# A three-layer mixer on one core: openings of several tiles, an earlier turn of two results, x in four transfers, and a store by two engines

## Chip, cores and metric

One core of a Trainium2 chip. The metric is the device time of one execution in microseconds. Three runs of the kernel before took 2793.35, 2796.71 and 2798.49 us; the median is 2796.71.

## What is computed

x has 512 rows of 1024 numbers, float32. A first layer normalises x, multiplies it with a wide matrix, and gives the parts of the product to four mixers, which are then gated, summed and multiplied with an output matrix. Two further layers, conditioned by a vector c, follow. Shortened from the reference:

```python
h = rmsnorm(x, norm_gain)
proj = h @ w_in
ys = (gated_deltanet(...), spatial_gating(...), rwkv7_time_mix(...), native_sparse_attention(...))
gates = jnp.split(jax.nn.sigmoid(merge), N_MIXERS, axis=-1)
mixed = sum(gates[i] * (ys[i] @ w_branch[i]) for i in range(4))
x = x + mixed @ w_out
for l in range(2):
    mod = (silu(c) @ ada_w[l] + ada_b[l])
    shift_m, scale_m, gate_m, shift_f, scale_f, gate_f = jnp.split(mod, 6, axis=-1)
    h = rms_norm(x, norm_mix_g[l]) * (1.0 + scale_m) + shift_m
    proj = h @ w_in[l]
    ...
    y = (g_a * (oa @ w_branch_a[l]) + g_b * (ob @ w_branch_b[l])) @ w_out[l]
    x = x + gate_m * y
    h = rms_norm(x, norm_mlp_g[l]) * (1.0 + scale_f) + shift_f
    x = x + gate_f * (jnp.square(jax.nn.relu(h @ w_mlp_up[l])) @ w_mlp_down[l])
return x
```

## The kernel before

The kernel is a row of stages, each a block in which every engine has its own program; a stage ends when all engines are through, and the next begins some 0.3 us later. x is held turned (`xT`, features on the partitions) as eight rows k of 128 features by 512 tokens. A matrix product is three TensorE products: both operands are cut into a high part (rounded, by ScalarE, "hi") and a low part (the rest, by DVE, "lo"), and hi x hi, lo x hi and hi x lo are added up in one of eight banks. A tile is one bank's worth: 8 k times 3 products of 128x128 by 512 columns.

Weights come through a ring of three slots (`Weights`, `feed` at L271 on SP's queue). For the first projection and the layers' input matrices each chunk is cut in four pieces (`split_hi` L219, `split_lo` L225). Every engine works its list strictly in order; waits are on counters that other engines raise.

The stages that the change touches:

- `load` (L966 on): one transfer brings x, TensorE turns it into eight banks, DVE copies them to `xT` (L1002). ScalarE issues the parameters' transfers, SP issues x and then the first weights.
- `rms`: a stage of its own. ScalarE squares eight rows (L1040), DVE adds them (L1061), TensorE multiplies the sum with ones (L1051), DVE takes the mean, ScalarE the root as Ln and Exp (L1045, L1046). Weight pieces of the first chunk are cut beside it.
- `first_projection`: DVE scales the rows (`Normalisation.vector_row`, L383), ScalarE makes hi, DVE makes lo (`vector_and_second`: two rows ahead, then lo and row in turns), and TensorE waits for `h_split` k by k in its first tile (L1185). The first chunk holds four tiles. `Squares` and `Normalisation.sums` (L351), `mean`, `root` do the same in the layers, where the squares are taken in the stage before.
- `operands` (L1898 on): DVE makes the matrices of the two recurrences, TensorE turns them into two banks each (`turn_out`, L1917), ScalarE copies the banks out (`features`, L1987). In the end B, A, R and K, and behind them the results of attention and gating (L1970, copies L2033).
- `merge` is a `gated_sum` over `split_products`. It cuts its operands in pieces of four k. DVE first scales all eight rows (`norm.vector`), then for each piece: a step of the guest (`Modulation`, which multiplies the layers' conditioning weights on DVE from its own transfers of 1 MB, issued by ScalarE when the stage begins), the lo of the weights, and the lo of x for four k.
- `queries_keys` (L2775): 16 tiles in three banks. Tile n + 3 waits until tile n is copied and squared (L2799, L2801); DVE then sums, scales and rotates; TensorE turns tile n - 2 (`turn`, L2786) behind tile n; the copy of tile n waits for the turn of tile n - 3.
- `mlp` (L3300): 64 tiles. `split(t)` cuts the weights of tile t into one of two buffers; ScalarE (L3205) and DVE (L3242) do it, and both wait until tile t - 2 is through. The first MLP has a guest too.
- `store`: TensorE turns `xT` back into eight banks, DVE copies each (L3328), SP sends out 512 KB for each pair.

The lines that set the order in the MLP's loop, for ScalarE:

```python
for t, (r, way, c) in enumerate(tiles):
    if t + 1 < N:
        split(t + 1)
    if guest:
        guest.scalar(act, t)
    if way == "up":
        act.wait_ge(*pe_done.at(t + 1))
```

Of the kernel before, what the change touches and what calls it, by code (L numbers as in the profile page):

```python
# [15 lines left out]
ACT = mybir.ActivationFunctionType  # L16
# [5 lines left out]
P = 128  # L22
# [314 lines left out]
class Normalisation:  # L337
# [4 lines left out]
    def __init__(self, kernel, gain, shift, rs, dst, squares=None, first_mean=None):  # L342
# [3 lines left out]
        self.squares, self.first_mean = squares, first_mean  # L346
# [33 lines left out]
    def vector_row(self, dve, k):  # L380
        if k == 0 and self.squares is not None:
            dve.wait_ge(*self.kernel.root_done.at(1))
# [467 lines left out]
class Kernel:  # L850
    def __init__(self, nc, arrays, out):
# [31 lines left out]
        self.x_landed = Signal(nc, "x_landed")  # L883
        self.mm_done = Signal(nc, "mm_done")
# [79 lines left out]
    def load(self):  # L964
# [3 lines left out]
        rows = self.take(2, P)  # L968

        with nc.Block() as block:  # L970
# [36 lines left out]
            def _(act):  # L1007
                for name, n in PAR_ROWS:
# [14 lines left out]


    def rms(self, name, gain, rs):


        nc = self.nc
        keep = self.top
        sq, total = self.take(ND, T), self.take(T)  # L1030
        self.norm = Normalisation(self, gain, None, rs, self.hT)
        pieces = PIECES_OF_CHUNK
        self.act_ready.order_of([("square", k) for k in range(ND)] + ["root"])
        self.dve_ready.order_of(["total", "mean"])
        with nc.Block() as block:
            @block.scalar
            def _(act):
                act.preload_act_table_set(LN_AND_EXP)
                for k in range(ND):
                    act.activation(sq[:, k, :], self.xT[:, k, :], ACT.Square).then_inc(*self.act_ready.step(("square", k)))  # L1040
                for _ in range(pieces):
                    self.w.split_hi(act)
                seq = self.order(act, self.act_order)
                act.wait_ge(*self.dve_ready.after("mean"))
                seq(act.activation(rs, rs, ACT.Ln))  # L1045
# [2343 lines left out]
```

## Time and profile before

| | |
|---|---|
| median of three runs | 2796.71 us |
| the profiled execution's own time | 2806.41 us |
| its span | 2804.7 us |
| TensorE busy | 2584.9 us, 92% |
| VectorE (DVE) busy | 1627.1 us, 58% |
| ScalarE (ACT) busy | 1056.1 us, 38% |
| mean granted TensorE clock | 0.952 |

The profile is of one execution. Its views: the page with sums over the span, windows (busy time of each engine between two times, and the clock that TensorE was granted, 1.00 being 2.4 GHz and 0.50 being 1.2 GHz), and the timeline (start, length, engine, line, what is written from what, and in brackets the idle time ahead and what ended it). PEld is TensorE's load of the stationary operand, which runs beside PE. A product's length in a row is longer than its step, since products overlap in the array: steps are counted from start to start.

### The profile page before, as it was taken

Reading aid. Unit: us, or ns where it says so; the run is one execution under the profiler, and the core shown is the slowest. Engines: PE = TensorE matmul, PEld = TensorE weight load, DVE = VectorE, ACT = ScalarE, POOL = GpSimd, SP = SyncE. Lnnn points to the kernel's source line nnn. Section 1 sums busy time; section 2 is a strip of 40 time slices with the busy share of each in tenths; the row PEclk is TensorE's granted clock in tenths of the full one; section 3 lists DMA queues with packets and bytes.
Section 4 is the critical chain, followed back from the end, with each engine's and each line's share of the span. In section 5 each row is a group of like instructions: output and inputs, shape, how many; then the busy total and the mean of one; then the engine's idle time right before and its main releaser. Section 6 shows DMA issues by size and latency. Waiting matters only on the chain. (4 is left out here: it accounts for less than half of the span.)

```text
span 2804.7 us, 37803 instructions
## 1 busy us (share of the span) xinstructions
PE 2584.9 (92%) x14861; PEld 2061.8 (74%) x14861; DVE 1627.1 (58%) x3102; ACT 1056.1 (38%) x2170; POOL 22.1 (1%) x68
## 2 busy tenths in 40 slices
PE   6998687899989999889989999898999899899999
PEld 4886577688767668767768888687577677688887
DVE  5645666887665686343477775563873533544444
ACT  3235422433455365442332222353653522422221
POOL 0001000000000000000000000000000000000000
PEclk8997898899989999999999999899999999899999
DMA  4220110576312201303335553121003032223220
GB/s 152 80 60 1 35 35 3 187 219 199 124 60 65 90 1 46 81 25 98 108 136 192 196 192 108 60 91 60 31 16 87 26 94 90 89 90 113 98 91 30
DMA packets 212218, 249.42 MB, mean 89 GB/s; under 512 B 13551, under 2 KB 125898, under 8 KB 212042
## 3 DMA queue, kind: packets, MB, share of 16 engines
q1 hardware_dynamic: 185504, 195.87, 21.8%
q10 hardware_dynamic: 26538, 51.14, 5.3%
q8 instruction: 119, 1.95, 0.3%
q14 instruction: 57, 0.47, 0.1%
HBM read 243.57 MB, written 2.10 MB: 88 GB/s over the span
## 5 line engine op out<-in xcount | busy, mean ns | idle before, releaser
L2558 ACT ACTIVATE weights_hi<-weight_ring 128x512 fp32r<-128x512 f32 (+1 forms) x240 | 143.8, 603 | 402.2 <-PE bank L2614 374.5
L2580 DVE TENSOR_TENSOR weights_lo<-weight_ring,weights_hi 128x512 fp32r<-128x512 f32 (+1 forms) x240 | 155.5, 652 | 223.4 <-ACT weights_hi L2558 223.3
L3205 ACT ACTIVATE weights_hi<-weight_ring 128x1024 fp32r<-128x1024 f32 x128 | 135.3, 1057 | 257.1 <-PE bank L3300 255.8
L2614 PE MATMUL bank<-h_hi,weights_hi 128*128 128x512 f32 x512 | 208.9, 408 | 14.8 <-DVE h_lo L2580 8.5
L3300 PE MATMUL bank<-h_hi,weights_hi 128*128 128x512 f32 x512 | 203.1, 397 | 13.2 <-DVE h_lo L422 12.3
L2614 PE MATMUL bank<-h_lo,weights_hi 128*128 128x512 f32 x512 | 204.4, 399 | 0.0
L3300 PE MATMUL bank<-h_lo,weights_hi 128*128 128x512 f32 x512 | 203.5, 397 | 0.0
L2775 PE MATMUL bank<-chunk_hi,h_hi 128*128 128x512 f32 x448 | 185.6, 414 | 18.1 <-DVE h_lo L422 15.5
L2614 PE MATMUL bank<-h_hi,weights_lo 128*128 128x512 f32 x512 | 202.0, 395 | 0.0
L3300 PE MATMUL bank<-h_hi,weights_lo 128*128 128x512 f32 x512 | 200.8, 392 | 0.0
L3300 PE MATMUL bank<-hidden_hi,weights_hi 128*128 128x512 f32 x512 | 199.4, 389 | 0.0
L3300 PE MATMUL bank<-hidden_hi,weights_lo 128*128 128x512 f32 x512 | 199.3, 389 | 0.0
L3300 PE MATMUL bank<-hidden_lo,weights_hi 128*128 128x512 f32 x512 | 199.2, 389 | 0.0
L2775 PE MATMUL bank<-weight_ring_lo,h_hi 128*128 128x512 f32 x448 | 179.8, 401 | 0.0
L2775 PE MATMUL bank<-chunk_hi,h_lo 128*128 128x512 f32 x448 | 179.7, 401 | 0.0
L3242 DVE TENSOR_TENSOR weights_lo<-weight_ring,weights_hi 128x1024 fp32r<-128x1024 f32 x128 | 156.4, 1222 | 20.1 <-ACT weights_hi L3205 20.0
L2614 PE MATMUL bank<-hidden_hi,weights_hi 128*128 128x512 f32 x384 | 151.9, 396 | 12.0 <-DVE hidden_lo L2580 12.0
L2614 PE MATMUL bank<-hidden_lo,weights_hi 128*128 128x512 f32 x384 | 151.4, 394 | 0.0
L2614 PE MATMUL bank<-hidden_hi,weights_lo 128*128 128x512 f32 x384 | 151.0, 393 | 0.0
L1484 PE MATMUL bank<-arena 128*128 128x128 f32 (+1 forms) x984 | 136.5, 284 | 6.6 <-ACT arena L1555 6.4
L1484 PEld LDWEIGHTS bank<-arena 128*128 128x128 f32 (+1 forms) x984 | 123.0, 196 | 16.4 <-ACT arena L1555 14.7
L3226 ACT ACTIVATE arena<-bank 128x512 f32<-128x512 f32 x64 | 38.4, 599 | 255.4 <-PE bank L3300 255.4
(495 smaller groups left out, 5407.5 us busy)
## 6 DMA issues: line engine op xcount, KB each, us to landing
arena<-in_ada_w ACTq DMA_DIRECT2D x48, 1024.0 KB, 5.2
weight_ring<-in_w_in SPq DMA_DIRECT2D x21, 2048.0 KB, 8.1
weight_ring<-in_w_in SPq DMA_DIRECT2D x65, 512.0 KB, 5.3
weight_ring<-in_w_mlp_up SPq DMA_DIRECT2D x16, 2048.0 KB, 9.2
weight_ring<-in_w_mlp_down SPq DMA_DIRECT2D x16, 2048.0 KB, 7.9
weight_ring<-in_w_out SPq DMA_DIRECT2D x6, 2048.0 KB, 7.9
weight_ring<-in_w_in SPq DMA_DIRECT2D x10, 1024.0 KB, 8.3
weight_ring<-in_w_branch_a SPq DMA_DIRECT2D x16, 512.0 KB, 6.4
```

The lines of the kernel that those rows point to most:

```text
L1484: ins = pe.matmul(self.bank[O_BANK + g % 2][:, lo:hi], turned[0:k, n % 2, b * P:(b + 1) * P], v, start=b == 0, stop=b == len(u["values"]) - 1)
L2558: act.activation(hi, src, ACT.Copy).then_inc(*hi_done.one())
L2580: dve.tensor_tensor(lo, src, hi.bitcast(F32), ALU.subtract).then_inc(*lo_done.one())
L2614: ins = pe.matmul(out, ws[a_][:, n % PIECES, k - k0, :], tile["x"][b_][:, k, :], start=k + a_ + b_ == 0, stop=last[n] and k == k1 - 1 and ...
L2775: ins = pe.matmul(self.bank[n % 3][:, 0:width], h[a_][:, k, i * P:(i + 1) * P], w[b_][:, k, :], start=k + a_ + b_ == 0, stop=k == ND - 1 a ...
L3205: act.activation(ws[0][:, t % 2], src[t // 4][:, :, c % 4 * P:c % 4 * P + P], ACT.Copy)\
L3226: act.activation(relu[:, c % 2, :], self.bank[t % NB][:], ACT.Relu).then_inc(*relu_done.one())
L3242: dve.tensor_tensor(ws[1][:, t % 2], src[t // 4][:, :, c % 4 * P:c % 4 * P + P], ws[0][:, t % 2].bitcast(F32), ALU.subtract).then_inc(*lo_ ...
L3300: ins = pe.matmul(self.bank[t % NB][:], ws[a_][:, t % 2, k, :], x[b_][:, k, :], start=k + a_ + b_ == 0, stop=k == ND - 1 and a_ == 1)
```

## The change

It has six parts. x comes in four transfers of 256 columns each, and TensorE turns two rows k per transfer. The squares and their sums are taken in `load`, beside the copies; the stage `rms` is gone, and product with ones, mean and root open the first projection, with the first chunk's pieces cut beside. In the first projection the four tiles of the first chunk are multiplied together, k by k. In `queries_keys`, where it normalises, the first three tiles are, and the turn of a tile comes behind the third tile after it. In the MLP the first two tiles are; their weights are cut ahead of the rows. In `operands` the two results are turned and copied ahead of B, A, R and K, in other banks. In `merge` DVE scales four rows, cuts the first piece, and then scales the other four. In `store` ScalarE copies every second bank, and each half is sent as soon as it is copied.

```diff
@@ load
+        PARTS = 4
+        width = D // PARTS
+        squares = Squares(self)
...
-                pe.wait_ge(*self.x_landed.all_of_stage(16))
                 for k in range(ND):
+                    if k % (ND // PARTS) == 0:
+                        pe.wait_ge(*self.x_parts[k * PARTS // ND].at(16))
...
                     dve.tensor_copy(self.xT[:, k, :], self.bank[k][:]).then_inc(*self.evac_dve.one())
+                    if k >= 2:
+                        squares.add(dve, k - 1)
+                squares.add(dve, ND - 1)
...
+                act.preload_act_table_set(LN_AND_EXP)
+                for k in range(ND):
+                    act.wait_ge(*self.evac_dve.at(k + 1))
+                    squares.square(act, k, self.xT[:, k, :])
...
-                sp.dma_start(x_tm, a["x"][0].rearrange("(i p) d -> p i d", p=P)).then_inc(*self.x_landed.dma())
+                for j in range(PARTS):
+                    cols = slice(j * width, (j + 1) * width)
+                    sp.dma_start(x_tm[:, :, cols], a["x"][0].rearrange("(i p) d -> p i d", p=P)[:, :, cols])\
+                      .then_inc(*self.x_parts[j].dma())
...
-    def rms(self, name, gain, rs):
...
@@ first_projection, tensor
+                norm.sums(pe)
...
+                for k in range(ND):
+                    pe.wait_ge(*h_split.at(k + 1))
+                    self.w.wait_parts(pe, ("p1", name), k)
+                    for t in range(opening):
+                        lo = tiles[t][3]
+                        for a_, b_ in ((0, 0), (1, 0), (0, 1)):
+                            ins = pe.matmul(self.bank[t][:], w[b_][:, k, lo:lo + P], h[a_][:, k, :], start=k + a_ + b_ == 0,
+                                            stop=k == ND - 1 and b_ == 1)
...
@@ first_projection, scalar
+                self.w.split_hi(act)
+                norm.root(act)
                 for k in range(ND):
+                    if k % 2 == 0 and k < ND - 2:
+                        self.w.split_hi(act)
                     norm.first_part(act, h[0][:, k, :], k).then_inc(*h_first.one())
...
@@ first_projection, vector
-                norm.vector_and_second(dve, second)
+                def piece(k):
+
+                    if k in (2, 4, 6):
+                        self.w.split_lo(dve)
+                norm.mean(dve)
+                self.w.split_lo(dve)
+                norm.vector_and_second(dve, second, piece)
...
@@ operands, tensor
+                for name, before, y, b0 in (("nsa", ("F", "q_in"), self.y_nsa, 2), ("gating", "rk", self.y_sg, 4)):
...
+                for name, before, b0 in (("B", "nsa", 2), ("A", "gating", 4), ("R", "rr", 6), ("K", "rv", 0)):
+                    pe.wait_ge(*act_done.after(before))
+                    pe.wait_ge(*dve_done.after(name))
+                    turn_out(name, b0)
...
@@ split_products, vector
-                if norm is not None:
-                    norm.vector(dve)
+                for k in range(ND // 2 if norm is not None else 0):
+                    norm.vector_row(dve, k)
...
+                    for k in range(ND // 2, ND if norm is not None and n == 0 else 0):
+                        norm.vector_row(dve, k)
...
@@ queries_keys, tensor
+                def opening():
...
+                        for i in range(3):
+                            for a_, b_ in ((0, 0), (1, 0), (0, 1)):
+                                ins = pe.matmul(self.bank[i][:, 0:width], h[a_][:, k, i * P:(i + 1) * P], w[b_][:, k, :],
+                                                start=k + a_ + b_ == 0, stop=k == ND - 1 and b_ == 1)
...
-                steps((0, project), (2, turn), beside=lambda step: guest.tensor(pe, step))
+                if norm is None:
+                    steps((0, project), (2, turn), beside=lambda step: guest.tensor(pe, step))
+                else:
+                    opening()
+                    steps((0, lambda n, c, i: project(n, c, i) if n >= 3 else None), (3, turn))
...
@@ mlp, scalar (vector alike: split(0), mean, split(1))
                 split(0)
+                split(1)
                 self.norm.root(act)
...
                 for t, (r, way, c) in enumerate(tiles):
-                    if t + 1 < N:
+                    if t and t + 1 < N:
                         split(t + 1)
...
@@ mlp, tensor
+                for k in range(ND):
+                    pe.wait_ge(*lo_done.at(k + 3))
+                    for t in range(2):
+                        for a_, b_ in ((0, 0), (0, 1), (1, 0)):
+                            ins = pe.matmul(self.bank[t][:], ws[a_][:, t, k, :], hs[b_][:, k, :], start=k + a_ + b_ == 0,
+                                            stop=k == ND - 1 and a_ == 1)
+                        if k == ND - 1:
+                            ins.then_inc(*pe_done.one())
...
@@ store
+            @block.scalar
+            def _(act):
+                for n in range(1, 8, 2):
+                    act.wait_ge(*self.mm_done.at(n + 1))
+                    act.activation(y[:, n // 2, 512:], self.bank[n][:], ACT.Copy).then_inc(*self.evac_act.one())
...
+                    for half, done in enumerate((self.evac_dve, self.evac_act)):
+                        cols = slice(half * 512, half * 512 + 512)
+                        sp.wait_ge(*done.at(i + 1))
+                        sp.dma_start(out[i][:, cols], y[:, i, cols]).then_inc(*self.stored.dma())
```

## Rows read from the trace of the kernel before

**Rows 1.** The page, busy time and share of each engine over the span:
```profile
PE 2584.9 (92%) x14861; PEld 2061.8 (74%) x14861; DVE 1627.1 (58%) x3102; ACT 1056.1 (38%) x2170; POOL 22.1 (1%) x68
```

**Rows 2.** Windows: length, busy by engine (count), granted clock, DMA share, GB/s:
```profile
31.98:40.47 8.49, 7.96 (x24) 5.38 (x25) 8.49 (x13) 5.33 (x9) 0.00 (x0) 0.77 0.00 1
40.47:57.11 16.64, 16.64 (x73) 13.51 (x72) 5.59 (x7) 1.64 (x2) 0.00 (x0) 1.00 0.00 1
504.34:506.47 2.13, 2.13 (x6) 1.65 (x5) 2.13 (x5) 0.00 (x0) 0.00 (x0) 0.50 0.00 0
793.50:818.60 25.10, 22.66 (x72) 16.22 (x73) 17.01 (x26) 10.90 (x18) 0.00 (x0) 0.72 0.00 1
1428.81:1444.11 15.30, 13.85 (x48) 9.28 (x48) 13.16 (x20) 6.65 (x10) 0.00 (x0) 0.90 0.40 140
1802.69:1828.30 25.61, 23.17 (x72) 16.57 (x73) 17.00 (x26) 9.75 (x16) 0.00 (x0) 0.71 0.02 8
2440.46:2455.04 14.58, 14.10 (x48) 9.95 (x49) 11.88 (x17) 6.12 (x8) 0.00 (x0) 0.82 0.01 1
```

**Rows 3.** Timeline of the start, all engines: start us, length us, engine, line:
```profile
10.31 0.69 DVE L1002 COPY xT<-bank 128x512 f32<-128x512 f32 x1 [10.31 <-PE bank L986]
...
19.46 4.33 DVE L1061 TENSOR_TENSOR arena<-arena 128x512 f32<-128x512 f32 x6
...
23.84 2.07 PE L1051 MATMUL bank<-arena,ones 128*128 128x512 f32 x2 [9.41 <-DVE arena L1061]
...
27.36 0.63 ACT L1046 ACTIVATE arena<-arena 128x512 f32<-128x512 f32 x1
...
31.98 0.79 PE L1185 MATMUL bank<-first_h_hi,first_chunk_hi 128*128 128x512 f32 x1 [6.07 <-DVE h_lo L421]
```

**Rows 4.** DMA from 0 to 60 us: rate in 40 slices, and issues to landing:
```profile
GB/s 0 74 360 407 395 397 409 399 389 354 349 349 348 376 388 390 283 0 0 0 0 0 0 0 5 0 0 0 11 0 0 0 0 0 0 0 0 0 14 265
...
arena<-in_x SPq DMA_DIRECT2D x1, 2048.0 KB, 8.2
```

**Rows 5.** Timeline of ScalarE, end of the root in layer 1:
```profile
1799.23 0.63 ACT L371 ACTIVATE scratch<-scratch 128x512 f32<-128x512 f32 x1
```

**Rows 6.** Timeline of TensorE and ScalarE, end of the operands stage:
```profile
333.88 1.94 PE L1917 MATMUL bank<-ident,weight_ring 128*128 128x128 f32 x8 [16.42 <-DVE weight_ring L2108]
...
340.23 1.91 PE L1970 MATMUL bank<-ident,arena 128*128 128x128 f32 x16
...
335.86 1.03 ACT L1987 ACTIVATE arena<-bank 128x1024 f32<-128x1024 f32 x1 [8.79 <-PE bank L1917]
...
341.35 1.93 ACT L2033 ACTIVATE arena<-bank 128x1024 f32<-128x1024 f32 x2
```

**Rows 7.** Timeline of DVE at merge's start, and a window behind it:
```profile
495.63 5.39 DVE L383 SCALAR_TENSOR_TENSOR hT<-xT,par,arena 128x512 f32<-128x512 f32 x8 [1.48 <-PEq L2467]
501.53 0.48 DVE L479 TENSOR_SCALAR arena<-arena,cond 128x512 f32<-128x512 f32 x1 [0.51 <-DMA arena<-in_ada_w]
...
503.36:531.36 28.00, 27.98 (x113) 22.42 (x114) 27.93 (x48) 12.32 (x23) 0.00 (x0) 0.94 0.52 160
```

**Rows 8.** Timeline of TensorE, behind the third tile of queries and keys:
```profile
818.64 0.60 PE L2786 MATMUL bank<-ident,arena 128*128 128x128 f32 x4
```

**Rows 9.** Timeline of ScalarE and DVE, second MLP, after its first tile:
```profile
2449.37 0.60 ACT L3226 ACTIVATE arena<-bank 128x512 f32<-128x512 f32 x1 [1.39 <-PE bank L3300]
...
2450.00 0.69 DVE L3263 TENSOR_TENSOR arena<-arena 128x512 f32<-128x512 f32 x1 [0.60 <-ACT arena L3226]
...
2451.80 1.22 DVE L3242 TENSOR_TENSOR weights_lo<-weight_ring,weights_hi 128x1024 fp32r<-128x1024 f32 x1
```

**Rows 10.** Timeline of TensorE, two products with ones after idle time:
```profile
1421.80 2.04 PE L351 MATMUL bank<-arena,ones 128*128 128x512 f32 x2 [2.50 <-PEq L2536]
...
1796.36 1.25 PE L351 MATMUL bank<-arena,ones 128*128 128x512 f32 x2 [2.90 <-PEq L3194]
```

**Rows 11.** Timeline of DVE, the store:
```profile
2795.87 4.87 DVE L3328 COPY arena<-bank 128x512 f32<-128x512 f32 x8 [0.98 <-PE bank L3320]
```

More of the change, by code:

```diff
@@ L380, in vector_row @@
     def vector_row(self, dve, k):
-        if k == 0 and self.squares is not None:
+        if k == 0 and self.open:
             dve.wait_ge(*self.kernel.root_done.at(1))
@@ L883, in __init__ @@
         self.x_landed = Signal(nc, "x_landed")
+        self.x_parts = [Signal(nc, f"x_part_landed_{j}") for j in range(4)]
         self.mm_done = Signal(nc, "mm_done")
@@ L1022, in load @@
         self.end_stage("load")
-    def rms(self, name, gain, rs):
[L1028 to L1045, printed above, removed]
-                act.activation(rs, rs, ACT.Exp, scale=-0.5).then_inc(*self.act_ready.step("root"))
-            @block.tensor
-            def _(pe):
-                pe.wait_ge(*self.dve_ready.after("total"))
-                pe.matmul(self.bank[0][:], self.ones[:], total, start=True, stop=True).then_inc(*self.mm_done.one())
-            @block.vector
-            def _(dve):
-                seq = self.order(dve, self.dve_order)
-                dve.wait_ge(*self.act_ready.after(("square", 1)))
-                ins = dve.tensor_tensor(total, sq[:, 0, :], sq[:, 1, :], ALU.add)
-                for k in range(2, ND):
-                    seq(ins)
-                    dve.wait_ge(*self.act_ready.after(("square", k)))
-                    ins = dve.tensor_tensor(total, total, sq[:, k, :], ALU.add)
-                ins.then_inc(*self.dve_ready.step("total"))
-                for _ in range(pieces // 2):
-                    self.w.split_lo(dve)
-                dve.wait_ge(*self.mm_done.at(1))
-                dve.tensor_scalar(rs, self.bank[0][:], 1.0 / D, EPS, ALU.mult, ALU.add)\
-                   .then_inc(*self.dve_ready.step("mean"))
-                for _ in range(pieces - pieces // 2):
-                    self.w.split_lo(dve)
-            @block.sync
-            def _(sp):
-                self.w.feed(sp)
-        self.top = keep
-        self.end_stage(name)
@@ L1078, in first_projection @@
+        return squares
     def first_projection(self):
@@ L1167, in _ @@
             def _(pe):
+                norm.sums(pe)
+                name = tiles[0][0]
+                opening = last.index(True) + 1
+                w = self.w.parts(("p1", name))
+                assert opening <= NB and all(tile[1] == "features" for tile in tiles[:opening])
+                for k in range(ND):
[7 more added lines that the diff above has]
+                        if k == ND - 1:
+                            ins.then_inc(*self.mm_done.one())
+                self.w.release(self.mm_done)
                 for t, (name, kind, i, lo, n) in enumerate(tiles):
+                    if t < opening:
+                        continue
                     key = ("p1", name)
@@ L2034, in _ @@
                        .then_inc(*act_done.step(name))
+                for name, b0 in (("B", 2), ("A", 4), ("R", 6), ("K", 0)):
+                    features(name, b0)
             @block.vector
@@ L2748, in queries_keys, with steps @@
         h, h_first, h_split = self.split_h, self.shifted, self.pool_ready
-        def steps(*stages, beside):
+        def steps(*stages, beside=None):
             for step in range(max(N + max(lag for lag, _ in stages), guest.LAST if guest else 0)):
@@ L2768, in project @@
                     for k in range(ND):
-                        if norm is not None and n == 0:
-                            pe.wait_ge(*h_split.at(k + 1))
                         if i == 0:
```

59 lines of the change are left out of this document (30 added, 29 removed).

## The prediction

> **What bounds the kernel now.** I read the page first: TensorE is busy 92% of the span [rows 1], so only stretches in which it waits or runs slowly can give much. Then I asked for windows of the places that the diff touches. The two rates come out there: 72 products of 512 columns in 16.64 us, so 0.231 us each at the full clock (2.4 GHz), and five steps in 2.13 us, so 0.426 us each at the lower one (1.2 GHz) [rows 2]. The same rows give the openings, that is a stage's first tiles, whose operand comes k by k from DVE. The tile of the first projection takes 8.49 us where 24 products at full clock are 5.5; the first three tiles of each layer's queries and keys take 25.10 and 25.61 us where 72 products are 16.6; the first two tiles of each MLP take 15.30 and 14.58 us where 48 are 11.1 [rows 2]. A granted clock of 0.77 over 8.49 us means 0.46 of it, 3.9 us, at the lower level; the MLPs give 3.1 and 5.2 us by the same sum. I take 4 us for a dense opening: it costs 4 x (1 - 0.231/0.426) = 1.8 us.
>
> The timeline of the start shows a chain with no TensorE work: copies of x, then squares and sums after all copies, then the product with ones, the root, and the first product only at 31.98 [rows 3]. The time ahead of and behind the profiled span is the run's 2806.4 less 2804.7, 1.7 us. The profiled execution is 9.7 us above the median shown (2796.7); I subtract the sum from either.
>
> **Start and first projection.** Removed: a stage of its own in which six sums ran from 19.46 to 23.79, behind squares that began only after all copies [rows 3]. x landed 8.2 us after issue; the queue moved about 400 GB/s in that stretch [rows 4], so 2 MB are 5.2 us and the remaining 3.0 us are lead and tail. A quarter (1.3 us of data) should land 4.3 us after issue, at 5.1, the last between 9.0 and 9.7: the stretch of weights with the narrowest rows moved at 348 to 354 GB/s [rows 4], and the quarters have narrow rows too. The first copy began 1.3 us after landing, so now at 6.4. DVE's queue then holds 8 copies of 0.69 and 7 sums of 0.72 (4.33/6) [rows 3], 10.6 us, and the parameters' copy, 0.4: to 17.4, later than the last quarter plus its own work, so DVE bounds this and the extra issues on SP are hidden. Weight issues behind them on SP move by some 1.5 us, under cover of that work. ScalarE's squares and its table load run beside. With 0.3 us for the stage boundary the product with ones starts at 17.7, not 23.84. From there to the end of the root took 4.15 us [rows 3], and in layer 1, where this same interleaved opening already stands, root's end to first product took 2.83 (1799.86 to 1802.69) [rows 2, 5]: first product at 24.7 instead of 31.98, -7.3. Four tiles together are 96 x 0.231 + 1.8 = 24.0 us; now tile 0 to tile 3 take 8.49 + 16.64 = 25.1: -1.1. Each k feeds 12 products, 2.8 us, more than DVE's 1.1 us per k (8.49/8) with a cut of weights, 1.2 us, on top of some, so TensorE no longer starves. **-8.4.** The next chunk's pieces, all cut at once behind the rows, have the rest of the opening as cover.
>
> **Operands.** Today attention's and gating's 16 transposes come last (340.23) and their two copies of ScalarE, 1.93 us, end the stage [rows 6]. Ahead of the last matrices TensorE idles 16.42 us and ScalarE 8.79 us [rows 6], so the moved work is hidden; K's copy ends the stage next. **-1.9.** B, now queued behind the moved steps on both engines, would be late only if they took more than that idle time. No DMA moves with them.
>
> **Merge.** DVE scales eight rows in 5.39 us, then must wait 0.51 for the first adaptive weights, which land at about 501.5, whatever DVE does [rows 7]. Its queue has this guest step ahead of the first split. So cutting the rows after the fourth lets DVE idle 3.2 us, the first product starts no earlier, and rows 4 to 7 (4 x 0.67 us) now stand behind it on DVE, which was busy 27.9 of the 28 us that follow [rows 7] and can't catch up: **+2.7**, bounds 0 and 2.7.
>
> **Queries and keys, twice.** 72 products at full clock plus 1.8 are 18.4 us against 25.1 and 25.6: -6.7 and -7.2. Added: three tiles end together and DVE and ScalarE work them off one by one, so the first turn, put behind the fourth tile, waits some 0.4 us for its scaling; bounds 0 and one tile, 5.6. At the end of the stage one more turn (busy 0.60 us [rows 8], of which I take 0.4 as its step) stands ahead of the last copy. So +0.8 each. **-12.3** for both.
>
> **MLPs, twice.** Two tiles together are 48 x 0.231 + 1.8 = 12.9 us. But their weights fill both split buffers. The third tile's weights can be cut only when tile 0 is done, now 0.5 us before the opening ends, and in both queues that cut stands behind tile 0's relu and squaring. In layer 1 relu to DVE takes 0.63 us, DVE's three steps 1.80, the cut 1.22 [rows 9]: 3.7 us from relu's start, so TensorE pauses 3.2 us. Sum 16.1 against 15.3 and 14.6: +0.8 and +1.5, **+2.3**. Then the clock. After an idle 2.50 us two products with ones took 2.04 us, the low rate; after 2.90 us another two took 1.25 [rows 10]. So the pause costs 0 or 1.8 us more; I take 1.0 each, **+2.0**. The Trainium skill, "TensorE: Matmul & The Clock Gate", section "Why this matters for your kernels", warns that idle gaps between bursts of products send the clock down; by that rule both pauses cost 1.8 and the whole sum below would be 1.6 us less gain. The rows here go both ways.
>
> **Store.** DVE's eight copies take 4.87 us [rows 11], 0.6 each; transfers follow the first pair. With halves the first issue comes one copy, 0.6 us, earlier; after that 2 MB of data bound the end. Eight issues instead of four are some 4 us on SP, about the same as the data. **-0.6**, bounds -1.5 and +1.
>
> Sum: -8.4 - 1.9 + 2.7 - 12.3 + 2.3 + 2.0 - 0.6 = **-16.2 us**, 0.6%. The profiled execution becomes 2790.2, the median 2780.5.
>
> **Rivals.**
> A: all parts do what they mean to. Merge's adaptive weights land early enough and the MLPs' third tile is not late; without +2.7, +2.3 and +2.0 the sum is -23.2: 2773.5. Against it: the DMA wait and the order of both queues. Chance 0.12.
> B: each quarter of x pays its own start. Four times 4.3 us land the last at 18.0; then 1.3 us and four steps of DVE and the parameters end the load at 22.4, not 17.4: -11.2, 2785.5. Against it: transfers issued together stream without a hole for 20 us [rows 4]. Chance 0.06. The Trainium skill, "DMA: Bandwidth & Descriptors", section "Bandwidth", has the rule to batch transfers to 1 MiB and more, and a fixed 2.0 us for each; estimated from its formula, four quarters in series need 12.8 us, and the sum would be some 0.7 us less gain.
> C: the joint end of tiles chokes DVE and ScalarE. If TensorE waits 2 us more in each of four such openings, -8.2: 2788.5. For it: in order queues and double buffers; against it: DVE was busy 58% and ScalarE 38% of the span [rows 1], so both can catch up. Chance 0.15.
> D, the other side: the dense openings run at the low clock to their end. Then 96, 144 and 96 products at 0.426 cost 16.9, 24.6 and 15.0 us more than taken: +40, 2837. It outweighs the gain from about 11 us of low clock in each opening, against 4. Against it: in all five the clock rose before the end although products were spaced [rows 2]. Chance 0.03.
> The change not reaching the path: were the first projection's gain given back by weights not yet landed, 2789; chance 0.02, since all weights issued at the start have landed when the rate falls to 0 at 25.5 us [rows 4], and the second chunk is needed at 48.
>
> **Chances and range.** Forecast 0.62. About 0.2%, 5.6 us, is what can be told from no change: above 2791.1 lie the upper end of C and of the forecast's own spread (clock phases at some twenty stage starts and the median, about 3 us each). Faster 0.90; same 0.07, a third of C and the last case; slower 0.03, D. The range 2771.5 to 2789.5 takes in A and B and most of C.
>
> **What would show it.** First product near 24.7; its four tiles 24 us with granted clock near 0.92; operands ending on K's copy; DVE idle about 3 us in merge after four rows; 18 to 19 us for three tiles; a pause of about 3 us ahead of each MLP's third tile, perhaps at half clock behind it; store's first issue 0.6 us earlier. Wrong if the first opening starves or any pause is absent.

## The result, and the profile after

The changed kernel took 2791.05 us (median of 20 runs, 2785.19 to 2802.30), the kernel before 2802.18 us (median of 20 runs of the same session, 2793.35 to 2808.32). The ratio is 0.9960, 95% interval 0.9951 to 0.9970: 11.1 us faster (8.4 to 13.7). The three runs shown ahead of the prediction had a median of 2796.71, which lies 5.5 us below that of the 20.

The profiled execution took 2793.79 us with a span of 2792.1; before it was 2806.41 and 2804.7.

The start, as DVE sees it (start, length, what, idle time before and its releaser):

```profile
5.96 0.69 DVE L1007 COPY xT<-bank 128x512 f32<-128x512 f32 x1 [5.96 <-PE bank L991]
...
10.33 0.68 DVE L1007 COPY xT<-bank 128x512 f32<-128x512 f32 x1
10.93 0.68 DVE L331 TENSOR_TENSOR arena<-arena 128x512 f32<-128x512 f32 x1
11.53 0.68 DVE L1007 COPY xT<-bank 128x512 f32<-128x512 f32 x1
...
14.53 1.48 DVE L331 TENSOR_TENSOR arena<-arena 128x512 f32<-128x512 f32 x2
15.92 0.38 DVE L1012 COPY par<-bank 128x219 f32<-128x219 f32 x1
```

and TensorE:

```profile
16.62 2.05 PE L351 MATMUL bank<-arena,ones 128*128 128x512 f32 x2 [5.21 <-PEq L974]
23.49 0.79 PE L1143 MATMUL bank<-first_h_hi,first_chunk_hi 128*128 128x512 f32 x1 [4.82 <-DVE h_lo L421]
```

Copies and sums now alternate every 0.60 us, and the first product starts at 23.49 where it started at 31.98 [rows 3]. The openings as windows (length, busy by engine with counts, granted clock, DMA share, GB/s), in the order first projection, layer 0's queries and keys, first MLP, layer 1's queries and keys, second MLP:

```profile
23.49:48.06 24.57, 24.57 (x97) 19.86 (x98) 17.48 (x22) 8.60 (x12) 0.00 (x0) 0.91 0.08 28
```

```profile
789.15:808.22 19.07, 19.07 (x76) 15.41 (x77) 12.16 (x17) 8.60 (x14) 0.00 (x0) 0.91 0.00 1
1418.78:1435.68 16.90, 13.86 (x48) 10.74 (x49) 12.14 (x19) 6.95 (x11) 0.00 (x0) 0.84 0.35 124
1794.77:1813.83 19.06, 19.06 (x72) 15.11 (x73) 11.38 (x16) 6.60 (x11) 0.00 (x0) 0.87 0.03 10
2425.87:2442.69 16.82, 13.79 (x48) 10.70 (x49) 10.90 (x17) 6.64 (x10) 0.00 (x0) 0.85 0.00 1
```

Where three or four tiles open together TensorE is busy all the time (24.57 of 24.57, 19.06 of 19.06): the starvation of [rows 2] is gone. The MLPs' openings got longer, 16.90 and 16.82 against 15.30 and 14.58 [rows 2], with some 3 us in which TensorE does nothing. The window at 789.15 holds four products of the next tile; the opening itself is 18.2 us.

Merge, on DVE:

```profile
487.62 2.74 DVE L383 SCALAR_TENSOR_TENSOR hT<-xT,par,arena 128x512 f32<-128x512 f32 x4 [1.49 <-PEq L2458]
493.85 0.49 DVE L479 TENSOR_SCALAR arena<-arena,cond 128x512 f32<-128x512 f32 x1 [3.49 <-DMA arena<-in_ada_w]
494.25 0.68 DVE L2571 TENSOR_TENSOR weights_lo<-weight_ring,weights_hi 128x512 fp32r<-128x512 f32 x1
494.86 2.49 DVE L2571 TENSOR_TENSOR h_lo<-hT,h_hi 128x512 fp32r<-128x512 f32 x4
497.27 2.73 DVE L383 SCALAR_TENSOR_TENSOR hT<-xT,par,arena 128x512 f32<-128x512 f32 x4
```

Four rows, 3.49 us of idle time for the adaptive weights, then the first cut, and rows 4 to 7 behind it; TensorE waits for them:

```profile
495.69 0.77 PE L2607 MATMUL bank<-h_hi,weights_hi 128*128 128x512 f32 x1 [8.81 <-DVE h_lo L2571]
502.01 0.47 PE L2607 MATMUL bank<-h_hi,weights_hi 128*128 128x512 f32 x1 [1.74 <-DVE h_lo L2571]
505.41 0.47 PE L2607 MATMUL bank<-hidden_hi,weights_hi 128*128 128x512 f32 x1 [0.39 <-DVE hidden_lo L2571]
```

The first MLP, on DVE:

```profile
1412.81 1.23 DVE L3255 TENSOR_TENSOR weights_lo<-weight_ring,weights_hi 128x1024 fp32r<-128x1024 f32 x1 [2.66 <-ACT weights_hi L3217]
1413.95 0.69 DVE L358 TENSOR_SCALAR scratch<-bank 128x512 f32<-128x512 f32 x1
1414.55 1.22 DVE L3255 TENSOR_TENSOR weights_lo<-weight_ring,weights_hi 128x1024 fp32r<-128x1024 f32 x1
1415.99 2.08 DVE L383 SCALAR_TENSOR_TENSOR hT<-xT,mod_gains,scratch 128x512 f32<-128x512 f32 x3 [0.23 <-ACT scratch L371]
...
1432.61 0.69 DVE L3277 TENSOR_TENSOR arena<-arena 128x512 f32<-128x512 f32 x1 [1.45 <-ACT arena L3239]
1433.34 0.43 DVE L3278 CAST hidden_hi<-arena 128x512 fp32r<-128x512 f32 x1
1433.80 0.69 DVE L3279 TENSOR_TENSOR hidden_lo<-arena,hidden_hi 128x512 fp32r<-128x512 f32 x1
1434.41 1.22 DVE L3255 TENSOR_TENSOR weights_lo<-weight_ring,weights_hi 128x1024 fp32r<-128x1024 f32 x1
```

and on TensorE:

```profile
1410.46 2.05 PE L351 MATMUL bank<-arena,ones 128*128 128x512 f32 x2 [2.50 <-PEq L2527]
1418.78 0.80 PE L3303 MATMUL bank<-h_hi,weights_hi 128*128 128x512 f32 x1 [6.28 <-DVE h_lo L422]
...
1435.68 0.50 PE L3323 MATMUL bank<-h_hi,weights_hi 128*128 128x512 f32 x1 [3.03 <-DVE weights_lo L3255]
```

Two cuts (1412.81 and 1414.55) now stand ahead of the rows. From the sums to the first product it takes 8.32 us, where it took 7.01 (1421.80 to 1428.81 [rows 2, 10]): a cost that my sum does not have. Then the pause: the third tile's cut stands behind DVE's three steps for tile 0.

The end of the operands:

```profile
332.56 1.03 ACT L1978 ACTIVATE arena<-bank 128x1024 f32<-128x1024 f32 x1 [0.15 <-PE bank L1909]
```

K's copy ends the stage, as [rows 6] had let me expect.

### The profile page after: what moved, and what is told of

Its sections match the earlier page's. It is cut to its first block and busy times, and to the rows that moved or that the text cites. A ratio compares the mean times of both kernels' runs of the same rounds, so it can differ in the third digit from the quotient of the medians.

```text
span 2792.1 us, 37803 instructions
## 1 busy us (share of the span) xinstructions
PE 2577.8 (92%) x14861; PEld 2062.2 (74%) x14861; DVE 1623.3 (58%) x3098; ACT 1059.0 (38%) x2174; POOL 22.1 (1%) x68
## 5 line engine op out<-in xcount | busy, mean ns | idle before, releaser
L2607 PE MATMUL bank<-h_hi,weights_hi 128*128 128x512 f32 x512 | 209.1, 408 | 17.2 <-DVE h_lo L2571 10.5
L2607 PE MATMUL bank<-h_lo,weights_hi 128*128 128x512 f32 x512 | 204.5, 399 | 0.0
L2607 PE MATMUL bank<-h_hi,weights_lo 128*128 128x512 f32 x512 | 202.0, 395 | 0.0
L3323 PE MATMUL bank<-h_hi,weights_hi 128*128 128x512 f32 x480 | 188.4, 393 | 6.1 <-DVE weights_lo L3255 6.1
L3323 PE MATMUL bank<-h_lo,weights_hi 128*128 128x512 f32 x480 | 189.5, 395 | 0.0
L3323 PE MATMUL bank<-h_hi,weights_lo 128*128 128x512 f32 x480 | 187.2, 390 | 0.0
L2767 PE MATMUL bank<-chunk_hi,h_hi 128*128 128x512 f32 x400 | 161.4, 403 | 3.9 <-PEq L1418 2.5
L2607 PE MATMUL bank<-hidden_hi,weights_hi 128*128 128x512 f32 x384 | 152.1, 396 | 12.4 <-DVE hidden_lo L2571 12.4
L2767 PE MATMUL bank<-weight_ring_lo,h_hi 128*128 128x512 f32 x400 | 157.3, 393 | 0.0
L2767 PE MATMUL bank<-chunk_hi,h_lo 128*128 128x512 f32 x400 | 156.9, 392 | 0.0
L1476 PEld LDWEIGHTS bank<-arena 128*128 128x128 f32 (+1 forms) x984 | 122.9, 196 | 16.4 <-ACT arena L1547 14.7
```

Source lines behind the costliest of these rows:

```text
L1476: ins = pe.matmul(self.bank[O_BANK + g % 2][:, lo:hi], turned[0:k, n % 2, b * P:(b + 1) * P], v, start=b == 0, stop=b == len(u["values"]) - 1)
L2607: ins = pe.matmul(out, ws[a_][:, n % PIECES, k - k0, :], tile["x"][b_][:, k, :], start=k + a_ + b_ == 0, stop=last[n] and k == k1 - 1 and ...
L2767: ins = pe.matmul(self.bank[n % 3][:, 0:width], h[a_][:, k, i * P:(i + 1) * P], w[b_][:, k, :], start=k + a_ + b_ == 0, stop=k == ND - 1 a ...
L3323: ins = pe.matmul(self.bank[t % NB][:], ws[a_][:, t % 2, k, :], x[b_][:, k, :], start=k + a_ + b_ == 0, stop=k == ND - 1 and a_ == 1)
```

## The experiments

Every kernel was timed in five rounds against the kernel before. With each I name the ratio to the kernel before and its 95% interval. Besides the ratios I use **stretches**: the time between two fixed VectorE instructions, the same two in every kernel (from the start for the first, to the end for the last), in all seventeen profiled executions (before, after, and fifteen below). "Old form" and "new form" say whether a kernel has the old or the changed order in that stretch.

**1. The MLPs' old opening in the changed kernel.**

```diff
                 split(0)
-                split(1)
                 self.norm.root(act)
```

(and the loops of DVE and TensorE as they were).

> The changed kernel with the old opening of the MLPs. Theory 1 (the new opening is a loss in its own place): from the two sums with ones to the third tile's first product it now takes 25.2 and 25.5 us where it took 22.3 and 22.9, because a second cut of weights stands ahead of the rows and because the third tile's cut comes late. Undone, both stretches go back to 22.3 and 22.9 within 0.7, and the run is 5.5 us (4 to 7) shorter than the changed kernel: ratio to the kernel before near 0.9940 where the change has 0.9960. Theory 2 (the missing part of the gain went to the clock in stages that the diff does not touch): the two stretches shorten, but the low clock turns up elsewhere and the run is within 1.5 us of the changed kernel, ratio 0.9955 to 0.9965.

Ratio 0.9940 (0.9926 to 0.9954), 5.6 us less than the changed kernel. Theory 1: the new opening is a loss where it stands. The stretch of the first MLP goes from 57.9 to 55.4 us, that of the second from 62.7 to 60.6.

**2. Merge's old order in the changed kernel.**

```diff
-                for k in range(ND // 2 if norm is not None else 0):
-                    norm.vector_row(dve, k)
+                if norm is not None:
+                    norm.vector(dve)
```

> The changed kernel with all eight rows of merge scaled ahead of its first cut. Theory 1 (rows 4 to 7 behind the guest's step cost their own time): DVE idles 0.3 to 0.6 instead of 3.5 us ahead of the guest's first step, the first product comes when it does now (8.0 to 8.9 us after DVE's first row), and merge ends 2.9 us earlier: ratio 0.9950. Theory 2 (a busy DVE catches up or TensorE is what bounds merge): no change, 0.9960.

Ratio 0.9947 (0.9935 to 0.9959), 3.6 us less; the stretch of merge is 45.4 us. Theory 1, with two details off. The weights had landed when eight rows were done, and DVE did not idle at all:

```profile
479.99 5.39 DVE L383 SCALAR_TENSOR_TENSOR hT<-xT,par,arena 128x512 f32<-128x512 f32 x8 [1.48 <-PEq L2458]
485.35 0.49 DVE L479 TENSOR_SCALAR arena<-arena,cond 128x512 f32<-128x512 f32 x1
```

And the first product came 7.2 us behind the first row, not 8.0 to 8.9. In the changed kernel it was 8.1 us in one profile and 7.4 in the other: it goes with the landing of the weights.

**3. The guest's first multiplication behind the first cut and rows 4 to 7.**

```diff
-                        if guest:
+                        if guest and n:
                             guest.vector(dve, n)
...
                         norm.vector_row(dve, k)
+                    if guest and n == 0:
+                        guest.vector(dve, 0)
```

> The changed kernel with the guest's first multiplication behind merge's first cut and its rows 4 to 7. Theory 1 (the loss of merge is the order of DVE's queue, in which a step that waits for adaptive weights stands ahead of the cut): the first product comes about 5 us after DVE's first row instead of 8.1, the rows 4 to 7 fill the idle time, and the run is 4 to 6 us shorter than the changed kernel: ratio 0.9939 to 0.9946. Theory 2 (the first product needs ScalarE's copies, which come late themselves, or the guest's products become late for their bank): at most 1 us shorter, 0.9957 or more.

Ratio 0.9947 (0.9934 to 0.9960), 3.6 us less; the stretch of merge is 45.5 us against 48.4 (mean of six with the change's order). DVE in merge:

```profile
479.68 2.74 DVE L383 SCALAR_TENSOR_TENSOR hT<-xT,par,arena 128x512 f32<-128x512 f32 x4 [1.49 <-PEq L2458]
482.33 0.68 DVE L2571 TENSOR_TENSOR weights_lo<-weight_ring,weights_hi 128x512 fp32r<-128x512 f32 x1
482.93 2.49 DVE L2571 TENSOR_TENSOR h_lo<-hT,h_hi 128x512 fp32r<-128x512 f32 x4
485.34 2.73 DVE L383 SCALAR_TENSOR_TENSOR hT<-xT,par,arena 128x512 f32<-128x512 f32 x4
487.99 0.48 DVE L479 TENSOR_SCALAR arena<-arena,cond 128x512 f32<-128x512 f32 x1
```

The idle time is filled, and it takes 4.1 us from first row to first product instead of 8.1. But the stretch is no shorter than with the old order (45.4 to 46.4): TensorE waits again ahead of k = 4, 1.39 us, and from the guest's step on DVE is busy 26.91 of 27.01 us (487.99 to 515.00), so DVE is what bounds this stretch. Theory 1 had the place right; the 4 to 6 us were too much, and the mend gives back only what the change had cost.

**4. A third pair of buffers for the MLP's third tile.** Rows 6 and 7 of the hidden values are free until tile 6.

```diff
+        free = [part[:, 6:8, :].rearrange("p r c -> p (r c)").rearrange("p (k c) -> p k c", c=P) for part in us]
+        cut = lambda b, t: free[b] if t == 2 else ws[b][:, t % 2]
...
-                    if t and t + 1 < N:
-                        split(t + 1)
+                    if t != 1 and t + 1 < N:
+                        split(t + 1 if t else 2)
```

> The changed kernel with the MLP's third tile of weights cut during the opening, into rows 6 and 7 of the hidden values, which are free until tile 6. Theory 1 (the pause of 3.0 us ahead of the third tile comes from two split buffers that are both full): the pause goes to under 0.4 us in both MLPs, the stretch from the sums to the third tile's first product becomes 22.2 and 22.5 us, and the run is 5 to 6.5 us shorter than the changed kernel: 0.9937 to 0.9943. Theory 2 (DVE's and ScalarE's queues behind the joint end are the limit): the pause moves to the fourth tile, and the gain is under 2 us, 0.9953 or more.

Ratio 0.9942 (0.9930 to 0.9955), 5.0 us less. TensorE no longer waits ahead of the third tile; in layer 0 it waits 0.74 us ahead of the fourth, in layer 1 not at all:

```profile
1417.62 0.79 PE L3305 MATMUL bank<-h_hi,weights_hi 128*128 128x512 f32 x1 [7.19 <-DVE h_lo L422]
1436.57 0.50 PE L3325 MATMUL bank<-h_hi,weights_hi 128*128 128x512 f32 x1 [0.74 <-DVE weights_lo L3257]
```

Theory 1, with a quarter of the pause moved on to the fourth tile in layer 0. The stretches are 54.4 and 59.8 us, against 54.7 and 60.1 in the old form (means of eight): even without the pause the new opening gains next to nothing, since the second cut ahead of the rows takes back what the dense opening gives.

**5. Load and first projection alone, on the kernel before.** (The parts of the diff from `load` to `first_projection`.)

> The kernel before with the load and the first projection of the change alone. Theory 1 (the whole saving of this part is on the path): first product near 23.5 instead of 31.98, first four tiles done 9.3 us earlier, ratio 0.9967 (0.996 to 0.9975). Theory 2 (later stages give part of it back, because something in them waits for a transfer of weights and not for TensorE): the first product comes as early, but under 6 us are left at the end, 0.998 or more.

Ratio 0.9966 (0.9952 to 0.9980): 9.5 us. Theory 1.

**6. Queries and keys alone, on the kernel before.**

> The kernel before with the openings of queries and keys alone. Theory 1 (each opening of three tiles saves what its starved products cost, less a late turn): 5.5 to 7.1 us each, ratio 0.9955 (0.9945 to 0.9965). Theory 2 (the joint end of three tiles chokes DVE and ScalarE): under 8 us in both, 0.9972 or more, with waits of over 1 us ahead of the fourth and fifth tile.

Ratio 0.9965 (0.9954 to 0.9976): 9.8 us, between the theories. There is no choking: in each layer one wait follows the joint end, 0.67 us, and it is for a cut of weights. Why it is less than the 12.3 us of my sum is in the next section.

**7. x in one transfer, in the changed kernel.** (`PARTS = 1`.)

> The changed kernel with x in one transfer; copies, squares and sums still follow one another at once. Theory 1 (DVE's chain from the first copy to the last sum takes 10 us wherever it begins, and quarters let it begin 4.3 us earlier): first copy near 10.3 and first product near 27.8, where the changed kernel has 5.96 and 23.49; the run is 4.3 us longer than the changed kernel, ratio 0.9975 (0.9965 to 0.9985). Theory 2 (four small transfers each pay a start of their own, so one transfer lands before the fourth quarter and loses little): first product under 25.5, ratio 0.9968 or less.

Ratio 0.9975 (0.9965 to 0.9985). First copy at 10.37, first product at 27.90: theory 1.

```profile
10.37 0.69 DVE L1007 COPY xT<-bank 128x512 f32<-128x512 f32 x1 [10.37 <-PE bank L991]
```

```profile
27.90 0.79 PE L1143 MATMUL bank<-first_h_hi,first_chunk_hi 128*128 128x512 f32 x1 [4.83 <-DVE h_lo L421]
```

So of the start's 8.5 us the quarters give 4.4 and the rest of the part (sums among the copies, one stage less) 4.1.

**8. Both mends (3 and 4) together.**

> The changed kernel with the guest's first multiplication behind merge's first cut and with the MLP's third tile of weights cut into free rows. Theory 1 (the two mends act in stages of their own and add up): 9 to 11 us shorter than the changed kernel, ratio 0.9925 (0.9910 to 0.9938). Theory 2 (what one stage gives, the clock takes back later): not better than either mend alone, 0.9942 or more.

Ratio 0.9920 (0.9907 to 0.9934), median 2779.10: 11.2 us less than the changed kernel. Theory 1: the two add up.

**9. The operands' order alone, on the kernel before.**

> The kernel before with the operands' order of the change alone. Theory 1 (the 16 transposes and two copies leave the end of the stage and are hidden in the 16.4 us in which TensorE waits): the stage ends 1.7 to 1.9 us earlier on K's copy, ratio 0.9994 (0.9985 to 1.0003). Theory 2 (B's transposes, now behind the moved ones, start late): B's first transpose follows DVE's result by over 0.5 us and the gain is gone, ratio 0.9997 or more.

Ratio 0.9986 (0.9976 to 0.9997), 3.9 us (0.8 to 6.7); the stretch at the stage's end is 12.1 us against 14.4 (mean of six). The moved 16 transposes run at once, and TensorE then still waits 14.67 us for the last matrices, B's first:

```profile
310.28 1.91 PE L1966 MATMUL bank<-ident,arena 128*128 128x128 f32 x16
326.86 1.94 PE L1917 MATMUL bank<-ident,weight_ring 128*128 128x128 f32 x8 [14.67 <-DVE weight_ring L2107]
```

Theory 1.

**10. The store alone, on the kernel before, and 11. the same a second time.**

> The kernel before with the store of the change alone. Theory 1 (data bound the end, and the first issue comes one copy earlier): from the last row of x to the end of the span 10.2 us instead of 10.6, ratio 0.9998 (0.9990 to 1.0007). Theory 2 (eight issues instead of four bound it): the last transfer is issued later than the last copy by over 2 us and the stretch is 10.6 us or longer.

Ratio 0.9982 (0.9972 to 0.9993): 5.0 us. Yet from the start of DVE's last row of x to the end it took 10.1 us against 10.6. The traces gave no 5 us at the end, and the stretches ahead of the store hold the same code. So I ran it again:

> The kernel before with the new store alone, a second time. Theory 1 (its 5 us were mostly chance in where the clock fell): ratio 0.9990 to 1.0005 now. Theory 2 (the run's end holds something that the profiled span does not show): again 0.9975 to 0.9988.

Ratio 1.0001 (0.9987 to 1.0014), with 10.2 us from the last row to the end: theory 1. The 5 us were in all likelihood chance; the traces show 0.4.

**12. The changed kernel without the openings of queries and keys.**

> The changed kernel with the old openings of queries and keys. Theory 1 (they give 12.4 us together, as their two stretches in the profiles say): 12.4 us longer than the changed kernel, ratio 1.0004 (0.9994 to 1.0014). Theory 2 (the clock takes some of it back in later stages, as the single-part run with 9.8 us hints): under 10 us longer, ratio 0.9995 or less, with more time at the low clock outside the openings than the changed kernel has.

Ratio 0.9997 (0.9985 to 1.0009), 10.4 us above the changed kernel's 0.9960: the second measurement that gives some 10 us. The ratio lies in theory 1's range, the 10.4 us between its 12.4 and theory 2's 10: the two are not told apart.

**13. The kernel before as if it were a changed one, and 14. the changed kernel a second time.**

> The kernel before, unchanged. Theory 1 (the clock's place in unchanged code is drawn anew in each execution): ratio 1.0000 within 0.0012, and its profile may show the stretch from 60 to 330 us at 262 to 266 us instead of 270.0. Theory 2 (it belongs to the kernel): that stretch is again 269 to 271 us, with over 50 us of low clock.

> The changed kernel, unchanged. Theory 1 (drawn anew): ratio 0.9960 within 0.0015; the same stretch at 262 to 266 us or at 270 to 271. Theory 2 (it belongs to the kernel): again 271 us with 55 us of low clock.

Ratios 0.9998 (0.9984 to 1.0011) and 0.9961 (0.9943 to 0.9978). What I had taken for a property of the kernel changed from one execution to the next. The same stretch of the same code, here in the kernel before, from its first profile and from its second:

```profile
60.00:330.00 270.00, 241.67 (x1340) 194.47 (x1338) 150.16 (x369) 104.38 (x243) 19.16 (x52) 0.90 0.16 46
```

```profile
60.30:323.00 262.70, 234.71 (x1340) 190.35 (x1338) 150.33 (x369) 104.16 (x243) 19.08 (x52) 0.92 0.17 47
```

The counts of instructions agree on every engine (but for two weight loads of 1338 and 1340); DVE and ScalarE are busy as long; TensorE's clock was 0.90 and 0.92, 51.8 and 40.4 us at the lower level, and the stretch is 7.3 us shorter. The changed kernel did the same: 271.4 us and then 264.1. Theory 1: drawn anew. It is not the chip either: experiments 1 to 4 ran on one chip in one session with the same code here, and the stretch took some 7 us less in 2 and 3 than in 1 and 4. Over all seventeen executions, measured from a fixed DVE instruction near 59 us to one near 330, it took 264.3 to 273.0 us with 37 to 55 us of low clock, and the two go together (correlation 0.98, 0.48 us of time for each us of low clock; the prediction's price, 1.8 us for 4, is 0.46).

**15. Beyond both mends: the MLPs' table load behind the two cuts, and by hand in layer 1 too.**

```diff
-                if l == 0:
-                    act.preload_act_table_set(LN_AND_EXP)
                 split(0)
                 split(1)
+                act.preload_act_table_set(LN_AND_EXP)
```

> The doubly mended kernel with ScalarE's table load of the MLPs put behind its two cuts of weights, and made by hand in layer 1 too, where it now happens twice. Theory 1 (ahead of the MLPs' first product the chain goes over ScalarE, so loads of 1.28 us count there): first product 7.4 instead of 8.3 us behind the sums in layer 0 and 7.4 instead of 8.7 in layer 1, 2.2 us shorter than the doubly mended kernel, ratio 0.9912 (0.9900 to 0.9924). Theory 2 (DVE's two cuts and rows bound that chain): under 0.7 us, ratio 0.9918 or more.

(The diff shows ScalarE's order against the doubly mended kernel.) Ratio 0.9900 (0.9884 to 0.9917), median 2774.88: the fastest version here, 28 us below the kernel before by the ratio. Layer 1, TensorE and then ScalarE:

```profile
2402.50 2.05 PE L351 MATMUL bank<-arena,ones 128*128 128x512 f32 x2 [2.50 <-PEq L2527]
2409.91 0.80 PE L3306 MATMUL bank<-h_hi,weights_hi 128*128 128x512 f32 x1 [5.36 <-DVE h_lo L422]
```

```profile
2402.47 2.00 ACT L3221 ACTIVATE weights_hi<-weight_ring 128x1024 fp32r<-128x1024 f32 x2 [1.03 <-PEq L2527]
2404.49 1.28 ACT L3225 ACT_TABLE_LOAD   x1
2405.79 0.63 ACT L368 ACTIVATE scratch<-scratch 128x512 f32<-128x512 f32 x1
2406.45 0.63 ACT L371 ACTIVATE scratch<-scratch 128x512 f32<-128x512 f32 x1
```

One load of 1.28 us where two stood, and 7.41 us from sums to first product in both layers, where it was 8.32 and 8.69: theory 1. These 2.2 us are what the traces show of it; the ratio fell by 5.6 us from experiment 8, and each of the two ratios has an interval of some 4 us either way.

## Why the prediction was right or wrong

The direction held. The size did not hold: 16.2 us forecast, 11.1 measured (8.4 to 13.7), and 2791.05 lies above the range's 2789.5. Two things are in this, and either alone would have left the result inside a range laid as wide about the forecast. The median of the three runs was 5.5 us below that of twenty, so a ratio right to the last digit would still have come out 5 us too low; my range added no room for it beyond about 3 us. And the sum was 5 us too large. The steps of it that failed are the gain of layer 1's queries and keys, 2.9 us too large, and the cost of the MLPs, 3.3 us too small; the start gave 1.5 us more than forecast and hid part of that. The stretches say where (us; mean over the executions that have the old form and those that have the change's form, with their number; experiments 1 to 15 provide both forms of each):

```
stretch                       forecast   old form (n)    new form (n)   difference
start and first projection      -8.4      60.4 (6)        50.5 (10)        -9.9
end of operands                 -1.9      14.4 (6)        12.8 (11)        -1.6
merge                           +2.7      45.7 (8)        48.4 (6)         +2.8
queries and keys, layer 0       -5.9      70.0 (7)        64.2 (10)        -5.8
first MLP                       +1.8      54.7 (8)        58.1 (6)         +3.3
queries and keys, layer 1       -6.4      68.3 (7)        64.8 (10)        -3.5
second MLP                      +2.5      60.1 (8)        64.4 (6)         +4.3
store                           -0.6      10.6 (5)        10.2 (12)        -0.4
sum                            -16.2                                      -10.7
```

The sum of the last column, -10.7, agrees with the ratio's -11.1. Between these stretches the code is the same; it took 2409.7 to 2421.1 us in the seventeen executions. Experiment 7 is left out of the first row, 3, 8 and 15 out of merge's, 4, 8 and 15 out of the MLPs', since they have neither form.

- **Start**: right, and a little more came. First product at 23.49 instead of the 24.7 forecast: TensorE's first transpose began 4.0 us after the issue (4.3 forecast for the landing), and copies and sums follow each other every 0.60 us where I took the busy time of 0.69 and 0.72 for the pace. Four tiles took 24.4 us (24.0).
- **Operands, merge, store**: right. Merge's mechanism was found in the order of DVE's queue and is what the trace shows; 2 and 3 confirm it from both sides. The store's first issue came 0.6 us earlier, as forecast, and the end 0.4.
- **Queries and keys, layer 0**: the size was right, 18.2 us for the opening (18.4). Of the added 0.8 one half came otherwise: the first turn, at 813.10, follows the fourth tile without idle time, and TensorE waits 0.67 us for a cut of weights in the tile behind it (818.60). That the size fits is luck.
- **Queries and keys, layer 1**: the term failed, by 2.9 us. The opening itself came out at 19.1 us (18.4). But I compared it with 25.61 us of one execution [rows 2], of which a granted clock of 0.71 was a sign: 0.29 x 2 x 25.6, some 15 us at the lower level. In its second profile the kernel before took 23.22 us for the same 72 products (the window's 73 count one that it only touches), at a clock of 0.87:

```profile
1795.42:1818.64 23.22, 19.73 (x73) 14.19 (x73) 17.02 (x26) 9.75 (x16) 0.00 (x0) 0.87 0.03 11
```

  So 2.4 us of what I called starvation was the draw of this one execution. Of the term's 2.9 us, 1.7 are the distance between this execution's stretch (70.0) and the mean of seven (68.3), and 0.7 the opening's 19.1 for 18.4; the last 0.5 stay open. In layer 0 the same opening had 20.5 to 23.9 us of low clock in and around it in all seven executions with the old form (10.2 to 13.7 in the ten with the new), in layer 1 10.2 in four, 17.1 in two and 20.5 in one.
- **MLPs**: the pause was right (3.0 us against 3.2 forecast, for the reason given; tile 0 ends three products, 0.7 us, ahead of the opening's end, where I took 0.5), the terms were too small by 3.3 us. One part was left out, so it stood in the sum at nothing: the second cut of weights ahead of the rows. From sums to first product it took 6.4 to 7.0 us in layer 0 and 7.8 to 8.3 in layer 1 in the eight executions with the old form, and 8.3 and 8.7 in the six with the new one: 1.6 and 0.7 us on average (1.3 and 0.4 in the first profiles). In layer 1 two table loads hide more of it. I had counted what the diff adds behind the opening and not what it adds ahead of it. The other was priced low: the two tiles took 13.9 and 13.8 us (the windows less 3.03 idle), not 12.9, and behind the pause of the second MLP the third tile ran at half clock in three of six executions, here in that of experiment 2 (its sums with ones, then the third tile):

```profile
2404.03 1.10 PE L351 MATMUL bank<-arena,ones 128*128 128x512 f32 x2 [2.51 <-PEq L2527]
...
2429.84 0.80 PE L3321 MATMUL bank<-h_hi,weights_hi 128*128 128x512 f32 x1 [3.04 <-DVE weights_lo L3253]
2430.43 0.63 PE L3321 MATMUL bank<-h_lo,weights_hi 128*128 128x512 f32 x1
2430.86 0.63 PE L3321 MATMUL bank<-h_hi,weights_lo 128*128 128x512 f32 x1
```

  against 0.50 and 0.39 us in the changed kernel's first profile. Those three stretches are 65.7 to 66.3 us, the other three 62.7 to 62.9: the pause costs 3 us more or nothing, where my upper bound was 1.8. Which of the two it is can be seen ahead of the opening. In the six executions with the change's form there are twelve such pauses, and behind five of them the clock fell a second time (three in layer 1 and, for a shorter time, two in layer 0, in experiments 3 and 12). In just these five the two products with ones had run at the full clock, 1.10 to 1.13 us for both; in the other seven they took 1.86 to 2.05. So where the first fall came behind the sums and not with them, a second came behind the pause; no run was made to test that. The rule of the Trainium skill that I weighed ("TensorE: Matmul & The Clock Gate", section "Why this matters for your kernels"), that idle gaps send the clock down, was thus nearer in the second MLP, in half of the executions.
- **Rivals**: B fell: four quarters stream, and one transfer costs 4.4 us (7). Against the batching rule of the Trainium skill ("DMA: Bandwidth & Descriptors", section "Bandwidth") splitting paid here, because DVE's chain of 10 us could begin 4.4 us earlier. (The fixed 2.0 us that the prediction takes from the Trainium skill stands on the same page under "Anatomy of one DMA", for transfers that GpSimd issues; SP issues these.) C fell: in the changed kernel one wait of 0.67 and one of 0.71 us follow the joint ends of queries and keys, both for a cut of weights. D fell: granted clock 0.87 to 0.91 in the dense openings. A fell by merge and the MLPs.

What stays open: which of the other differences of a few tenths are real. Part sums of ratios do not settle it; the single parts together give more than the whole (9.5 + 9.8 + 3.9 + the mean of the two stores, 2.4, less 5.6 and 3.6, is 16.4, against 11.1), each with an interval of some 3 us either way. The stretches are the finer ruler, and what makes the clock fall elsewhere from one execution to the next was not tried.

## What to carry to other kernels

When a diff interleaves an opening, list what it puts ahead of the first product as well as behind the last: a second operand to cut, a full pair of buffers, a guest that waits for a transfer. Price a stretch from two executions before calling its length a wait, and read its granted clock first; a stage that is slow at 0.71 may be fast at 0.87 with nothing changed. For effects of a few us in 2800, compare the same stretch over many traces, in old and new form, and not the totals alone.

## What the runs showed of the hardware

- Identical instructions took 262.7 and 270.0 us in two executions of one kernel, with 40.4 and 51.8 us at 1.2 GHz; one chip showed the same 7 us of difference within a session. Over seventeen executions all unchanged code spread by 11.4 us, as much as the whole change gives.
- A kernel against itself in five rounds gave 0.9998 with an interval of 0.0027, and one with 0.4 us of real change gave 0.9982 once and 1.0001 once. A single interval that excludes 1 by 0.0007 is no proof at this size.
- In layer 0's queries and keys the low clock ended sooner with the dense opening: 12.0 us of it on average in the stretch (10.2 to 13.7), against 22.9 with waits of 0.8 us among the products (20.5 to 23.9). In layer 1 it was 10.2 us in all ten dense openings, but also in four of the seven with waits.
- A pause of 3.0 us between two tiles was followed by a second fall of the clock in the five MLPs whose two sums with ones had run at the full clock (1.10 to 1.13 us), and in none of the seven whose sums took 1.86 to 2.05.
- Vector instructions listed with 0.69 us follow each other every 0.60 us: their lengths, added up, overstate what a full queue takes.
